# A two-layer streaming encoder step on eight cores: the sliding-window attention redone by chunk

## The chip, the cores and the metric

The program runs on the eight NeuronCores of one Trainium2 chip. Each core takes 128 of the 1,024 prompt tokens with a halo of 64, the 16 meta tokens, and one of eight sample streams of 16 tokens: 224 token columns in the first layer, 144 in the second. The metric is device time in microseconds of the slowest core.

## What is computed

The changed part is the attention of the second layer. Queries of 16 heads (64 wide, 4 heads to a key/value head) see the keys of their own chunk of 64 tokens and of the chunk before it, 16 pinned meta keys, and a learned sink per head that takes part in the softmax but has no value row:

```python
s_meta = jnp.einsum('bnqkgd,bjkd->bkgnqj', q, k_meta).astype(jnp.float32) * scale
s_loc = jnp.einsum('bnqkgd,bnjkd->bkgnqj', q, kb).astype(jnp.float32) * scale
...
p = jax.nn.softmax(jnp.concatenate([s_meta, s_loc, sink], axis=-1), axis=-1)
return p[..., :META], p[..., META:-1]
...
out = (jnp.einsum('bkgnqj,bjkd->bnqkgd', p_meta, v_meta.astype(jnp.float32))
       + jnp.einsum('bkgnqj,bnjkd->bnqkgd', p_loc, vb.astype(jnp.float32)))
return out.reshape(B, S, B_Q_HEADS * B_HEAD_DIM).astype(xn.dtype) @ w_o
```

Ahead of it stand a matrix-memory layer, its FFN, and the shared key/value projection with rotary encoding; behind it the output projection, an FFN and a final norm. All is fp32 in accuracy: each weight block is split in a high and a low fp32r part.

## The kernel before

**The weight stream.** Every weight is a block of 128x1024 fp32 (512 KB), in one fixed order: `... gu0` (44 blocks), `dn0` (22), `kk` (2), `vv` (2), `q1` (8), `o1` (8), `gu1` (44), `dn1` (22). The sync queue (SP) loads blocks into four `raw` buffers, and issues block i when the low part of block i-4 is done. ACT rounds a block to `ring_hi` (L386), DVE subtracts to get `ring_lo` (L1147), six ring slots deep. `split_to(up_to(p + AHEAD))` in the programs of ACT and DVE says how far the splits have gone at that place of the program; `AHEAD` is 5. Each engine runs its instructions in the order in which they are written, so a split that waits for DMA, or for the other engine, holds everything behind it on its engine.

**A weight group.** `wide` (L793, L794) multiplies one block with the high and low parts of the activations in 16 matmuls. `group` runs eight of these pairs into one of four PSUM banks. `bank_free` waits until the bank's former result is read.

**Entry to the attention.** The residual groups of `dn0` produce `xb` (input of keys and values) and `xa` (input of queries). PE then runs `kk` 0 and 1, the norm's statistics (`stats`), 48 matmuls for `vv`, and two rotary swaps of the keys (L1030). ACT takes the square roots (`roots`, L402 and L405), DVE the reciprocals.

**The attention loop** runs over i = 0 to 12. At step i, PE runs q group i, the rotary swap of group i-1, `values` of item i-4, `scores` of item i-2 and `probs_t` (transposes) of item i-3. An item is a pair of heads (0 to 7), or 8, the sample tokens; the order is 0 to 6, 8, 7. `scores` makes for each head a mask matmul (L1050, 208 columns) and a 64-row fp32 matmul (L1051, 208 columns) in a bank of its own. DVE takes the maxima (L1570), folds in the sinks in two tiny steps (L1577, L1580) and later adds the sink's exponential (L1587) and takes the reciprocal. ACT runs the exponentials (L614) with sums, copies transposed probabilities out (L631, L632) and rounds the result (L641). POOL multiplies with the rotary cosine, adds (L719), and normalises the first six items (L319). After the last q group come the steps that have no q group; then the `o1` groups start when all nine items are in `xb`.

**Behind it.** `residual` on DVE does for each `o1` group: two adds from PSUM (L1468, L1471), the low part of the group before (L1152), and the split of a block five further on (L1147). The first `gu1` group needs all eight.

## Time and profile before

| | |
|---|---|
| three runs | 643.65, 646.92, 647.43 us; median 646.92 |
| profiled execution | 647.89 us; span 646.1 us on core 4, the slowest |
| spans of the eight cores | 635.5 to 646.1 us |
| TensorE, its weight loads | busy 603.6 us (93%), 552.1 us (85%) |
| VectorE (DVE), ScalarE (ACT), GpSimd (POOL) | 444.8, 360.0, 71.4 us |
| chain that ended last | PE 66%, DMA 13%, DVE 13% |
| DMA | 113.04 MB, 175 GB/s on average |

The page divides the span into 40 slices of 16.15 us. TensorE is full nearly everywhere except at the end of the attention, where the granted clock drops and the DMA rate falls to zero:

| slice from (us) | 420 | 436 | 452 | 468 | 485 | 501 |
|---|---|---|---|---|---|---|
| PE busy, tenths | 9 | 9 | 8 | 8 | 9 | 9 |
| PE clock, tenths | 9 | 9 | 6 | 6 | 9 | 9 |
| GB/s | 165 | 117 | 46 | 27 | 249 | 207 |

### The profile page before, as it was taken

What the parts mean: (1) busy time and instruction counts of PE and PEld (TensorE: products, weight loads), DVE (VectorE), ACT (ScalarE), POOL (GpSimd) and SP (SyncE); (2) the same over time, 40 slices, a digit from 0 to 9 for tenths busy, and PEclk for the clock granted to TensorE, in tenths of its full rate; (3) what the DMA queues carried; (4) which work ended last, traced back from release to release, by engine and by line L of the source; (5) the groups of instructions that cost most, each with busy time, mean ns of one, the idle gap of its engine ahead of it and who ended that gap; (6) DMA issues with size and microseconds to landing.
All of it is one profiled execution on the core that took longest, in us unless ns stands there. A gap on an engine that the chain in (4) does not pass through costs nothing.

```text
span 646.1 us, 10444 instructions; the slowest of 8 cores (635.5 to 646.1 us)
## 1 busy us (share of the span) xinstructions
PE 603.6 (93%) x3973; PEld 552.1 (85%) x3973; DVE 444.8 (69%) x834; ACT 360.0 (56%) x695; POOL 71.4 (11%) x88
## 2 busy tenths in 40 slices
PE   2899999999998999999999999899889999988995
PEld 2799988887876798999999999887579998987995
DVE  4672898734446785879986677766528788887674
ACT  3456654543243474667765565665437766666563
POOL 0040000500002330000000111143003000000121
PEclk9999999999998999999999999999669999999898
DMA  5887248423420189777867567753108787877881
GB/s 148 244 276 230 98 137 253 129 87 112 131 66 0 59 198 182 226 226 223 239 212 220 153 207 224 200 165 117 46 27 249 207 245 227 252 226 229 233 251 42
DMA packets 31450, 113.04 MB, mean 175 GB/s; under 512 B 3528, under 2 KB 3992, under 8 KB 31400
## 3 DMA queue, kind: packets, MB, share of 16 engines
q1 hardware_dynamic: 31256, 111.84, 59.1%
q8 instruction: 32, 0.52, 0.4%
q10 hardware_dynamic: 144, 0.53, 0.3%
q14 instruction: 18, 0.15, 0.1%
HBM read 110.25 MB, written 2.33 MB: 174 GB/s over the span
## 4 chain that ended last, share of the span: by engine, by line
PE 66%; DMA 13%; DVE 13%; ACT 3%; issue 3%; SPq 1%; POOL 0%; DVEq 0%; ACTq 0%
PE psum L793 27%; PE psum L794 12%; DMA raw<-in_weights 11%; PE psum L745 6%; PE psum L746 6%; PE psum L747 6%; DVE ring_lo L1147 6%; PE psum L1051 1%; DMA raw<-in_xt 1%; PE psum L1070 1%; PE psum L1050 1%; DMA raw<-in_xm 1%; DVE hid L1244 1%; DVE hid L1506 1%; ACT ring_hi L386 1%
## 5 line engine op out<-in xcount | busy, mean ns | idle before, releaser
L386 ACT ACTIVATE ring_hi<-raw 128x1024 fp32r<-128x1024 f32 x193 | 201.7, 1055 | 125.4 <-DMA raw<-in_weights 80.4
L1147 DVE TENSOR_TENSOR ring_lo<-raw,ring_hi 128x1024 fp32r<-128x1024 f32 x193 | 235.1, 1228 | 46.0 <-ACT ring_hi L386 45.9
L793 PE MATMUL psum<-xa,ring_hi 128*128 128x448 f32 (+1 forms) x864 | 247.6, 361 | 8.5 <-DVE hid L1244 4.7
L794 PE MATMUL psum<-xa,ring_lo 128*128 128x224 f32 (+1 forms) x864 | 214.6, 248 | 0.0
L793 PEld LDWEIGHTS psum<-xa,ring_hi 128*128 128x128 f32 x864 | 162.2, 188 | 18.6 <-DVE hid L1244 6.2
L794 PEld LDWEIGHTS psum<-xa,ring_lo 128*128 128x128 f32 x864 | 165.3, 191 | 0.0
L793 PE MATMUL psum<-hid_hl,ring_hi 128*128 128x448 f32 (+1 forms) x352 | 102.2, 365 | 2.8 <-DVE hid_hl L1514 2.2
L794 PE MATMUL psum<-hid_hl,ring_lo 128*128 128x224 f32 (+1 forms) x352 | 88.2, 251 | 0.0
L793 PEld LDWEIGHTS psum<-hid_hl,ring_hi 128*128 128x128 f32 x352 | 68.2, 194 | 6.2 <-DVE hid_hl L1514 2.6
L794 PEld LDWEIGHTS psum<-hid_hl,ring_lo 128*128 128x128 f32 x352 | 69.3, 197 | 0.0
L745 PE MATMUL psum<-wk_hi,ring_hi 128*128 128x264 f32 x112 | 33.9, 303 | 14.3 <-DVE wk_lo L1179 11.0
L1244 DVE TENSOR_TENSOR gate_n<-gate_n,psum 128x224 f32<-128x224 f32 (+1 forms) x60 | 20.6, 343 | 38.2 <-ACT gate_n L455 37.9
L793 PE MATMUL psum<-xb,ring_hi 128*128 128x448 f32 (+1 forms) x144 | 43.8, 377 | 1.6 <-DVE xb L1152 0.7
L674 POOL TENSOR_TENSOR square_sum<-square_sum,squares 128x224 f32<-128x224 f32 (+1 forms) x30 | 33.8, 1128 | 79.2 <-ACT squares L395 78.3
L455 ACT ACTIVATE gate_n<-psum 128x224 f32<-128x224 f32 (+1 forms) x60 | 18.8, 313 | 37.1 <-PE psum L794 37.1
L794 PE MATMUL psum<-xb,ring_lo 128*128 128x224 f32 (+1 forms) x144 | 36.9, 256 | 0.0
L672 POOL COPY square_sum<-squares 128x224 f32<-128x224 f32 (+1 forms) x5 | 3.4, 689 | 292.6 <-ACT squares L395 292.6
L745 PEld LDWEIGHTS psum<-wk_hi,ring_hi 128*128 128x128 f32 x112 | 22.7, 203 | 15.0 <-issue 10.9
L746 PE MATMUL psum<-wk_lo,ring_hi 128*128 128x264 f32 x112 | 33.3, 297 | 0.0
L747 PE MATMUL psum<-wk_hi,ring_lo 128*128 128x264 f32 x112 | 33.3, 297 | 0.0
L793 PEld LDWEIGHTS psum<-xb,ring_hi 128*128 128x128 f32 x144 | 28.6, 198 | 4.0 <-DVE xb L1152 1.4
L794 PEld LDWEIGHTS psum<-xb,ring_lo 128*128 128x128 f32 x144 | 29.1, 202 | 0.0
(300 smaller groups left out, 892.9 us busy)
## 6 DMA issues: line engine op xcount, KB each, us to landing
raw<-in_weights SPq DMA_DIRECT2D x184, 512.0 KB, 4.9
x_stats<-in_x_rows SPq DMA_DIRECT2D x7, 512.0 KB, 6.8
raw<-in_xm SPq DMA_DIRECT2D x7, 512.0 KB, 5.5
raw<-in_xt SPq DMA_DIRECT2D x6, 512.0 KB, 7.4
h<-in_h SPq DMA_DIRECT2D x1, 896.0 KB, 10.8
small<-in_small SPq DMA_DIRECT2D x1, 842.5 KB, 8.0
y<-y SPq DMA_DIRECT2D x2, 288.0 KB, 2.2
c_sample<-in_cs_in ACTq DMA_DIRECT2D x1, 514.0 KB, 3.6
```

The costliest lines, as they stand in the source:

```text
L386: act.activation(hi, x, ACT.Copy).then_inc(w_hi, 1)
L455: act.activation(dst, psum[:, bank, 0:N0 - c0], ACT.Copy).then_inc(first_d, 1)
L674: pool.tensor_tensor(acc[:, c0:N0], acc[:, c0:N0], sq[:, j % 2, c0:N0], ALU.add).then_inc(sum_done, 1)
L745: pe.matmul(out, wh, xh, start=first, stop=False)
L746: pe.matmul(out, wh, xl, start=False, stop=False)
L747: return pe.matmul(out, wl, xh, start=False, stop=last)
L793: pe.matmul(out[:, 0:2 * n], hi, x[:, k, :, c0:N0], start=first, stop=False)
L794: return pe.matmul(out[:, 0:n], lo, x[:, k, 0, c0:N0], start=False, stop=last)
L1050: pe.matmul(out, row_hi[:], mask_hi[:], start=True, stop=False)
L1051: m = pe.matmul(out, q1[r, z, 0:OWN], k1[r, b, 0:KEYS], start=False, stop=True)
L1147: dve.tensor_tensor(lo, x, hi.bitcast(F32), ALU.subtract).then_inc(w_lo, 1)
L1244: dve.tensor_tensor(dst, dst, psum[:, bank, n:2 * n], ALU.add).then_inc(done, 1)
```

## The change

- **Scores by chunk.** Queries are stored block-diagonally (`q_diag`): for each of the two chunks, a 128x128 matrix with the first head in rows 0 to 63 and the second in rows 64 to 127. One 128-row fp32 matmul per chunk over 144 keys (the two visible chunks and the meta keys) replaces one 64-row matmul per head over all 208. One fp32r matmul of 292 columns over 34 rows writes sink and mask for both chunks into the same bank; column 0 is the sink, so a single maximum, exponential and sum cover it. The small sink steps of DVE and ACT go. q carries the scale -1/8, the maxima become minima. The sample item is built in the same way.
- **Keys and values.** k is added by DVE (one part) and POOL (three) into chunk layout, q by DVE (rows 64 to 127) and POOL (rows 0 to 63) together. `values` becomes three matmuls per head: meta (32 rows, 128 columns) and two chunks (128 rows, 64 columns). Meta tokens are copied behind the sample tokens in `xb` (POOL), and ACT and DVE write v with two extra copies on ACT.
- **Constant rows.** Two small loads and POOL casts, written between its sums for the first FFN and for `kv`, build the sink and mask rows; four memsets stand there too. DVE and ACT lose their preparations.
- **Order.** Each q group is cut in two halves of eight matmuls, with swap and `values` between them and `scores`, `probs_t` behind the second. The lag of `scores` shrinks from two steps to one. ACT does rotary part and weight split first, then exponentials, then `probs_out`. An Exp of one column, with its table load, follows the roots. The first four `o1` groups run k = 0 to 6 as filler around the last `values`, then k = 7 of all four.
- **Outputs.** k and v go out as they now lie in SBUF (four transfers on SP in place of two), and the host puts them in order.

The core of the diff:

```diff
-            split_to(up_to(AT["kk", 1] + AHEAD))
-            for j in range(N_KK):
-                rope_first(j, G_KK + j, 0, (used, AT["kk", j] + 1))
+            rope_first(0, G_KK, 0, (used, AT["kk", 0] + 1), 1.0)
+            split_to(up_to(AT["kk", 0] + AHEAD))
+            rope_first(1, G_KK + 1, 0, (used, AT["kk", 1] + 1), 1.0)
             roots(2, 0)
-            split_to(up_to(AT["vv", 1] + AHEAD))
+            act.activation(warm[:], epsc[:], ACT.Exp)
+            split_to(up_to(AT["vv", 0] + AHEAD))
...
+            act.wait_ge(v1_dve, 2)
+            act.activation(vm[64:VBN, :], vs[64:VBN, :], ACT.Copy, scale=field("meta_rows")[64:VBN, :]).then_inc(v1_act, 1)
+            rope_first(N_KK, G_Q1, OWN0, (used, AT["q1", 0] + 1), -SCORE_SCALE)
...
+            for i in range(1, N_Q1):
+                rope_first(N_KK + i, G_Q1 + i, OWN0, (used, AT["q1", i] + 1), -SCORE_SCALE)
+                split_to(up_to(AT["q1", i] + AHEAD))
+                exponentials(i - 1)
+                if i >= 2:
+                    probs_out(i - 2)
+                    attn_round(i - 2)
...
+                    pe.matmul(psum[:, score_bank(n), 0:ROWS_M], srow[0:LO_ROW + 2, z, :], mrow[0:LO_ROW + 2, :], start=True, stop=True)
+                    for c in range(2):
+                        m = pe.matmul(x[:, c, 1:], qb[:, z % 4, c, :], kb[:, z // GROUP, c, :], start=False, stop=True,
+                                      skip_group_check=True)
...
+            for s in range(N_Q1):
+                q_half(s, 0)
+                if s:
+                    swap_halves(N_KK + s - 1, (G_Q1 + s - 1) % 4, 2 * N1, N1)
+                if s >= 3:
+                    values(s - 3)
+                q_half(s, 1)
+                if s:
+                    scores(s - 1)
+                if s >= 2:
+                    probs_t(s - 2)
...
+            pe.wait_ge(x_lo[5], N_ITEM - 1)
+            for j in range(4):
+                bank_free(G_O1 + j)
+                ready(AT["o1", j])
+                o_part(j, range(KD - 1))
                 if j == 0:
+                    values(8)
+            pe.wait_ge(x_lo[5], N_ITEM)
+            for j in range(4):
+                o_part(j, (KD - 1,)).then_inc(used, 1)
```

On ACT, from the end of `dn0` to the first q group, the order before was (`ring_hi` is a weight split, the four are `vv` 1 and `q1` 0 to 2):

```order
L386 ACTIVATE ring_hi<-raw 128x1024 x4
L455 ACTIVATE rope_t<-psum 128x224 x2
L402 ACTIVATE rms<-psum,eps 128x224
L405 ACTIVATE rms_col<-psum,eps 112x2
L386 ACTIVATE ring_hi<-raw 128x1024 x2
L455 ACTIVATE rope_t<-psum 128x144
```

and is now, at the same place:

```order
L399 ACTIVATE ring_hi<-raw 128x1024
L618 ACTIVATE rope_t<-psum 128x224
L417 ACTIVATE rms<-psum,eps 128x224
L423 ACTIVATE rms_col<-psum,eps 128x1
L424 ACTIVATE rms_col<-psum,eps 96x1
L624 ACT_TABLE_LOAD
L624 ACTIVATE warm<-eps 128x1
L399 ACTIVATE ring_hi<-raw 128x1024 x2
L656 ACTIVATE v_chunks<-psum,rstd_col 128x256
```

The split of `q1` 2 has moved from before the rotary parts to behind the roots and the table load. On DVE, in the same place, nothing has moved: four splits still stand ahead of the keys' rotary sums (before, then after):

```order
L1147 TENSOR_TENSOR ring_lo<-raw,ring_hi 128x1024 x4
L1244 TENSOR_TENSOR rope_t<-rope_t,psum 128x224 x2
L1157 RECIPROCAL rstd<-rms 128x224
L1159 RECIPROCAL rstd_col<-rms_col 112x2
L1544 TENSOR_TENSOR cos_r<-small,rstd 128x224
```

```order
L1235 TENSOR_TENSOR ring_lo<-raw,ring_hi 128x1024 x4
L1620 SCALAR_TENSOR_TENSOR rope_t<-psum,rope_t 128x224 x2
L1245 RECIPROCAL rstd<-rms 128x224
L1249 RECIPROCAL rstd_col<-rms_col 128x1
L1250 RECIPROCAL rstd_col<-rms_col 96x1
L1638 TENSOR_TENSOR cos_r<-small,rstd 128x224
```

So the last of those four is the one that ACT now delivers later. On PE, what stands between two q groups in the middle of the loop, before (swap, values, scores, transposes):

```order
L1030 MATMUL psum<-rope_t,small 128x144
L1086 MATMUL psum<-probs_t,v_tm 64x128
L1087 MATMUL psum<-probs_t,v_tm 64x128
L1086 MATMUL psum<-probs_t,v_tm 64x128
L1087 MATMUL psum<-probs_t,v_tm 64x128
L1050 MATMUL psum<-mask_hi,row_hi 128x208
L1051 MATMUL psum<-k_t,q_t 128x208
L1050 MATMUL psum<-mask_hi,row_hi 128x208
L1051 MATMUL psum<-k_t,q_t 128x208
L1070 MATMUL psum<-small,probs_b 112x128 x2
L1070 MATMUL psum<-small,probs_b 96x128 x2
```

and now, from the swap in the middle of one group to the transposes behind it (the q half is four such pairs):

```order
L1067 MATMUL psum<-rope_t,small 128x144
L1152 MATMUL psum<-probs_t,v_meta 64x128
L1155 MATMUL psum<-probs_t,v_chunks 64x64 x2
L1152 MATMUL psum<-probs_t,v_meta 64x128
L1155 MATMUL psum<-probs_t,v_chunks 64x64 x2
L840 MATMUL psum<-xa,ring_hi 128x288
L841 MATMUL psum<-xa,ring_lo 128x144
...
L1119 MATMUL psum<-mask_rows,sink_rows 128x292
L1121 MATMUL psum<-k_chunks,q_diag 128x144 x2
L1137 MATMUL psum<-small,probs_b 128x128 x2
L1137 MATMUL psum<-small,probs_b 32x128 x2
```

Three matmuls take the place of four for an item's scores, six that of four for its values, and half a q group now stands between them.

## Rows read from the trace of the kernel before

**Rows 1.** Page: span of the profiled core.
```profile
span 646.1 us, 10444 instructions; the slowest of 8 cores (635.5 to 646.1 us)
```

**Rows 2.** Stretches (window by window): length, PE, PEld, DVE, ACT, POOL busy, clock, DMA share, GB/s.
```profile
450.20:475.60 25.40, 20.79 (x120) 13.53 (x118) 10.28 (x37) 10.46 (x43) 3.14 (x5) 0.63 0.13 42
495.60:600.00 104.40, 97.07 (x750) 94.48 (x750) 84.09 (x160) 68.00 (x139) 0.00 (x0) 0.98 0.81 237
595.00:600.00 5.00, 3.46 (x15) 3.29 (x16) 3.68 (x8) 2.53 (x4) 0.00 (x0) 0.67 0.74 277
```

**Rows 3.** Timeline of PE at the entry: start us, us, line, tiles, [idle before].
```profile
412.43 0.35 PE L745 MATMUL psum<-ring_hi,xb 128*112 128x256 f32 x1
...
418.11 0.92 PE L1030 MATMUL psum<-rope_t,small 128*128 128x224 f32 x4
420.28 0.40 PE L793 MATMUL psum<-xa,ring_hi 128*128 128x288 f32 x1 [1.25 <-DVE rope_b L1539]
```

**Rows 4.** Timeline of ACT at the entry.
```profile
412.95 0.25 ACT L405 ACTIVATE rms_col<-psum,eps 112x2 f32<-112x2 f32 x1
...
428.21 1.28 ACT L614 ACT_TABLE_LOAD   x1
```

**Rows 5.** Timeline of DVE at the entry.
```profile
413.54 0.68 DVE L1244 TENSOR_TENSOR rope_t<-rope_t,psum 128x224 f32<-128x224 f32 x2
...
418.67 1.25 DVE L1147 TENSOR_TENSOR ring_lo<-raw,ring_hi 128x1024 fp32r<-128x1024 f32 x1 [0.97 <-ACT ring_hi L386]
...
420.44 0.86 DVE L1552 TENSOR_SCALAR v_tm<-psum,rstd_col 112x256 f32<-112x256 f32 x2
```

**Rows 6.** Timeline of PE: one step of the attention loop.
```profile
438.07 0.38 PE L793 MATMUL psum<-xa,ring_hi 128*128 128x288 f32 x1
...
440.08 0.45 PE L1030 MATMUL psum<-rope_t,small 128*128 128x144 f32 x2
440.46 0.45 PE L1086 MATMUL psum<-probs_t,v_tm 112*64 112x128 f32 x4
...
441.06 0.36 PE L1050 MATMUL psum<-mask_hi,row_hi 2*128 2x208 f32 x1
441.35 0.62 PE L1051 MATMUL psum<-k_t,q_t 64*128 64x208 f32 x2
...
442.73 0.65 PE L1070 MATMUL psum<-small,probs_b 128*112 128x128 f32 x4
443.13 0.38 PE L793 MATMUL psum<-xa,ring_hi 128*128 128x288 f32 x1
```

**Rows 7.** Timeline of ACT in the same step.
```profile
438.35 0.38 ACT L631 ACTIVATE probs_t<-psum 112x256 f32<-112x256 f32 x1 [1.65 <-PE psum L1070]
...
438.89 0.43 ACT L614 ACTIVATE probs_b<-psum,softmax_stats 128x208 f32<-128x208 f32 x1
...
440.55 1.05 ACT L386 ACTIVATE ring_hi<-raw 128x1024 fp32r<-128x1024 f32 x1
```

**Rows 8.** Timeline of DVE: the row maxima of one step.
```profile
442.84 0.59 DVE L1570 TENSOR_REDUCE softmax_stats<-psum 128x2 f32<-128x416 f32 x1 [0.75 <-PE psum L1051]
```

**Rows 9.** Timeline of POOL: before the last residual, and in that step.
```profile
359.43 0.85 POOL L672 COPY square_sum<-squares 128x224 f32<-128x224 f32 x1 [122.82 <-ACT squares L395]
...
440.38 0.88 POOL L319 TENSOR_TENSOR probs_b<-probs_b,softmax_stats 128x416 f32<-128x416 f32 x1 [3.23 <-DVE softmax_stats L1589]
```

**Rows 10.** Timeline of PE in the tail of the attention.
```profile
469.15 0.47 PE L1094 MATMUL psum<-probs_s_t,v_tm 16*64 16x64 f32 x2
...
475.65 0.61 PE L793 MATMUL psum<-xb,ring_hi 128*128 128x288 f32 x1 [0.71 <-DVE xb L1595]
```

**Rows 11.** Timeline of DVE behind the attention.
```profile
479.59 0.30 DVE L1468 TENSOR_TENSOR h<-h,psum 128x144 f32<-128x144 f32 x1 [3.99 <-PE psum L794]
...
482.94 1.22 DVE L1147 TENSOR_TENSOR ring_lo<-raw,ring_hi 128x1024 fp32r<-128x1024 f32 x1
...
484.91 1.22 DVE L1147 TENSOR_TENSOR ring_lo<-raw,ring_hi 128x1024 fp32r<-128x1024 f32 x1
```

More of the change, by code:

```diff
@@ L637, in attn_round @@
+                w = 32 if ITEMS[n] < 8 else TS
+                act.activation(pt[0:rows, n % 2, 0:256], psum[0:rows, 6, 0:256], ACT.Copy).then_inc(pte, 1)
+                act.activation(pt[64:64 + w, n % 2, 256:512], psum[0:w, 6, 256:512], ACT.Copy).then_inc(pte, 1)
             def attn_round(n):
-                z, pv = STEPS[n], psum[:, 7, 0:P]
+                z, pv = ITEMS[n], psum[:, 7, 0:P]
                 act.wait_ge(pvd, n + 1)
@@ L1015, in _, with swap_halves @@
             stats(2, 4, 0)
+            def swap_halves(n, bank, at_col, w):
+                pe.wait_ge(rope_sum, n + 1)
+                pe.matmul(psum[:, bank, at_col:at_col + w], field("swap"), rt[:, n % 2, 0:w], start=True, stop=True).then_inc(swapped, 1)
             banks = [bank_free(G_VV), bank_free(G_VV + 1)]
+            pe.wait_ge(dup_x, 1)
             for b in range(N_VV):
@@ L1075, in probs_t @@
                 m.then_inc(ptd, 1)
             def values(n):
-                z = STEPS[n]
+                z, p = ITEMS[n], pt[:, n % 2, :]
                 pe.wait_ge(pte, 2 * n + 2)
+                if n == 0:
+                    pe.wait_ge(v1_act, 3)
                 if n:
                     pe.wait_ge(x_lo[5], n)
-                if z < 8:
-                    for u in range(2):
+                for u in range(2):
+                    out = psum[64 * u:64 * u + 64, 7, 0:P]
+                    if z < 8:
@@ L1096, in values @@
-                m.then_inc(pvd, 1)
-            for i in range(N_ATT):
-                if i < N_Q1:
-                    group(G_Q1 + i, AT["q1", i], xa, 4 if i == 0 else None, OWN0)
-                if 0 <= i - 1 < N_Q1:
-                    swap_halves(N_KK + i - 1, (G_Q1 + i - 1) % 4, 2 * N1, N1)
-                if at_step(i - 4):
-                    values(i - 4)
-                for n in abreast(i - 2)[0:1]:
-                    scores(n)
-                if at_step(i - 3):
-                    probs_t(i - 3)
-                for n in abreast(i - 2)[1:]:
-                    scores(n)
@@ new lines, in _, with o_part @@
+            probs_t(6)
+            scores(7)
+            scores(8)
+            values(6)
+            probs_t(7)
+            probs_t(8)
+            values(7)
+            def o_part(j, ks_):
+                hi, lo = blocks(AT["o1", j], P)
+                for k in ks_:
+                    m = wide(psum[:, (G_O1 + j) % 4, :], hi[:, k, :], lo[:, k, :], xb, k, OWN0, k == 0, k == KD - 1)
+                return m
+            pe.wait_ge(x_lo[5], N_ITEM - 1)
[3 more added lines that the diff above has]
+                o_part(j, range(KD - 1))
+                if j == 0:
+                    values(8)
@@ L1116, in _ @@
+            pe.wait_ge(x_lo[5], N_ITEM)
+            for j in range(4):
+                o_part(j, (KD - 1,)).then_inc(used, 1)
+            for j in range(4, N_O1):
                 group(G_O1 + j, AT["o1", j], xb, None, OWN0)
```

495 lines of the change are left out of this document (272 added, 223 removed).

## The prediction, made before the changed kernel ran

> **What bounds the kernel now.** I read the page first: the span is 646.1 us [rows 1], and the time of that execution is 647.89 us, so 1.8 us lie outside the span; it is 1.0 us above the median of the runs. Then the stretches. From the end of the last q group (450.2) to the first `o1` matmul (475.6) PE's mean clock is 0.63 and 42 GB/s are moved [rows 2]: the stretch begins at full clock (2.4 GHz) and goes on at half (1.2 GHz). x us of 25.4 at full clock give a mean of 0.63 for x = 6.6, so the clock falls some 6.5 us after the last q group. From 495.6 to 600, 237 GB/s flow and PE is busy 97.07 of 104.4 us [rows 2]. There a 512 KB block (0.524 MB) takes 2.2 us by DMA, and 16 q- or gu-matmuls take 2.0 us (from 438.07 to 440.08, [rows 6]): the second layer's FFN goes at the pace of the stream. The stream cannot restart before DVE splits a block behind the first `o1` group, since all buffers are full in the tail. So the term that decides is **when the first `o1` group is complete**, because the stream, and DVE's chain, hang on it: 479.6 now [rows 11]. Behind it DVE goes on at 1.97 us a group (482.94 to 484.91, [rows 11]), which is as slow as PE, and the remaining time is a constant as long as both shift together.
>
> **Scores, values, transposes on PE, per item.** Before, a step is 5.06 us (438.07 to 443.13): q group 2.01, swap 0.38, values 0.60, scores 1.67, transposes 0.40 [rows 6]. A mask matmul is 0.29, so an fp32 score matmul of 208 columns is 1.67/2 - 0.29 = 0.54. Now: one mask matmul of 292 columns, 0.29 plus 84 columns at 2.4 per ns, 0.32; two fp32 matmuls of 144 columns over 128 rows. The swap is exactly such a matmul, 0.38 [rows 6]; scaled down from L1051 it would be 0.44. Scores cost 1.08 to 1.20; I take 1.08, since the swap has the shape. That saves 0.6 an item. Values: 256 columns per head as before, but six matmuls for four. If they overlap as now, 0.60. The sample's 64-column values, which change between 80 and 16 rows, took 0.47 each at half clock [rows 10], so about 0.2 at full: six of them 1.2. I take the middle, 0.9, as two of the six change rows. Transposes: still four, 0.40. PE then needs 2.0 + 0.38 + 1.08 + 0.40 + 0.9 = 4.8 us a step, against 5.06.
>
> The Trainium skill says (TensorE: Matmul & The Clock Gate, Part 2: What happens when you issue a matmul) that a weight load is pulled ahead of a running matmul only where their row groups don't conflict. By that rule the 32-row meta matmul between 128-row ones loads in the open: values would cost nearer 1.2 than 0.6, and a step 5.1. The L1094 row agrees in direction; no row has exactly this mix.
>
> **But the step is now a chain over ACT.** The exponentials stand ahead of `probs_out`, which the values in the middle of the next group need. From the start of an item's scores: scores 1.08, drain 0.1, minima 0.46 (L1570 takes 0.59 for 416 columns [rows 8]; for 290 it would be 0.41 in proportion, and I leave some fixed part), two exponentials with their sums 0.8 (0.43 each now [rows 7], 63 columns shorter), `probs_out` 0.65 (0.54 to its successor, 438.35 to 438.89 [rows 7], plus the second's drain), semaphores 0.1: values start 3.15 us after the scores. On PE alone they could start after 1.08 + 0.40 + 1.0 + 0.38 = 2.86. So a step lasts 3.15 + 0.9 + 1.0 = 5.05 us: the whole PE gain is waited away. ACT's split of 1.05 [rows 7] fits while DVE has no maxima yet. POOL's normalise shrinks from 0.88 [rows 9] to about 0.7, and lies with its q addition inside the step.
>
> **Entry.** The keys' rotary sums on DVE wait for four splits, and the high part of the last, `q1` 2, now follows roots and table load on ACT. Roots end at 413.2 [rows 4], 0.1 more for the extra column; the table load takes 1.28 (it stood at 428.21, hidden, [rows 4]); then the tiny Exp 0.1, the high part 1.05, the low part 1.2 (1.25 at 418.67, [rows 5]), and the sum 0.35: PE's first swap can start at 417.3. Its first half of `vv` ends at 412.43 + 2.84 = 415.3 (48 matmuls from 412.43 to 418.11, [rows 3]), so PE waits 2.0. With swap 0.46, second half 2.84 and swap 0.46 q group 0 starts at 421.1; before it was 420.28, behind a 1.25 wait for the sine that goes away [rows 3]. Cost 0.8. Next, PE's swap of q 0 needs ACT's rotary part, which stands behind a copy that waits for both v columns of DVE. Before, DVE went from 413.54 to 421.3 (420.44 + 0.86) with that chain [rows 5]. It now starts 3.4 later, has no 0.97 wait for a split, but 0.6 for the k additions and about 0.8 waiting for POOL's cosines, which start when the tables are there: 425.1. Copy, rotary part and sum on ACT and DVE, 0.3 each: 426.0. PE has run one and a half q groups by 424.1 and waits 1.9. Scores of item 0 follow one step behind, not two, so nothing covers split (1.05 + 1.2), sine 0.3 and the additions 0.8: PE waits 1.5 again, and about 1.0 at the next. Sum at the entry 0.8 + 1.9 + 1.5 + 1.0 = 5.2.
>
> **End of the loop.** PE's work up to the end of q 7: 8 groups 16.1, 7 swaps 2.5, 5 values 4.5, 6 scores 6.5, 5 transposes 2.0 = 31.6, plus 4.4 of waits at the entry and 5 waits of 0.3: q 7 ends at 421.1 + 37.5 = 458.6. It was 450.2, but with one score and two values fewer done.
>
> **Tail.** From there: scores 6, transposes 5, swap, values 5 start at +3.15, end at +4.05; transposes 6, the sample scores (about 1.0), scores 7 take it to +6.6, where the clock falls if it does as before. At half clock: values 6 1.7, transposes 0.9 and, behind `probs_out` again, 1.0, with 0.8 of waiting, the sample's values 8 x 0.40 = 3.2 [rows 10], rounding on ACT and DVE 0.7: +15.2. The first `o1` filler starts at 473.8, 1.8 earlier than 475.65 [rows 10]. Now the price of the filler: group 0 isn't complete when its seven pairs are done. It needs 7 pairs at half clock (3.2), `values` (8) 1.7, three times seven pairs at 0.25 (5.2) and one pair: 10.4 us, against 3.95 before (475.65 to 479.6). It is complete at **484.2**, 4.6 later than 479.6. PE has then four groups nearly done, but DVE takes them one by one at 1.97, splits between, so nothing is regained; PE waits in front of `gu1`, and the stream restarts 4.6 us later.
>
> **What costs nothing.** POOL's memsets and casts: it is idle for 122.8 us ahead of 359.43 [rows 9]; by 0.88 for 416 columns three casts of 1280 take 8 us and the rest a few more. Uncovered they would cost some 10 us at `dn0`. The copies for the meta tokens run during `kk` 1. Four output transfers in place of two go out near 495, with 64-byte pieces among them: 0 to 1 us of stream, I take 0.4.
>
> **Sum.** 647.9 + 4.6 + 0.4 = 652.9 us against its own execution; the median lies 1.0 lower, so **652 us**, 0.8% above. This is within 1%, which is about what a measurement of this kernel can tell from no change.
>
> **Rivals.**
> (a) *The clock holds in the tail*, as dense halves run until 458.6 and `o1` fillers come early. Then the tail to the fillers is 11.7 in place of 15.2 and the fillers 8.1 in place of 10.4: group 0 complete at 478.4, 1.2 earlier than now; with values at 0.6, another 3 us. 640 to 647, say 645. For it: after q 7 there are 15 us without dense work where there were 25. Against: that is still more than twice the 6.5 after which it fell [rows 2]. Chance 0.22. This is the side of faster.
> (b) *The clock falls at the entry.* PE waits 6.4 us between 415.3 and 433. From 595 to 600 it was busy 3.46 of 5 us and the mean clock fell to 0.67 [rows 2]; between 424 and 429 it will be busy under 2. At half clock the two or three steps there lose 1 to 1.5 us each: 3 to 5 us more, 655 to 660. It decides if PE's waits at the swap of q 0 and scores 0 are both over 1 us. Chance 0.25.
> (c) *The late first group is not passed on*: the stream has slack, and PE, which is four groups ahead, decides. It would be done with `o1` at about 492.7, as now 493.7; about 647. For it: PE is full up to 520. Against: 237 GB/s from 495.6 on. Chance 0.13.
> The forecast, 648 to 656: 0.40.
>
> **How the numbers follow.** Two thirds of the forecast's case and all of (c) lie within 1% (640.5 to 653.4), as does most of (a): 0.26 + 0.13 + 0.17 = 0.56, rounded to 0.54. Slower by over 1%: 0.14 of the forecast and 0.21 of (b): 0.34. Faster by over 1%: the end of (a) and what I overlook: 0.12. The range takes (a) from 642 and (b) to 660.
>
> **What would show it.** In the profile after: PE idle near 2 us ahead of the first rotary swap, released by DVE's `rope_t`, and again ahead of the swap of q 0; a step of 5.0 to 5.1 us with a wait of about 0.3 for ACT's `probs_t`; values of 0.9; q 7 ending near 458; half clock from about 465 to 479; DVE's first `o1` add near 484 and an idle PE ahead of `gu1`. Steps below 4.8 us, a first add before 480, or a DMA rate after 500 that is not near 237 GB/s would make it wrong.

## The result and the profile after

The changed kernel takes 662.63 us (median of four runs, 657.39 to 665.81) against 646.92 for the kernel before on the same chip (median of three runs; a fourth, at 699.94, fell in a slower state that some executions of any kernel show, and is left out): a ratio of 1.0247 (95% interval 1.0196 to 1.0297). A second set gave 1.0229 (1.0201 to 1.0258), so the changed kernel is slower by some 2.3%. The forecast was 652, at most 660. The profiled execution took 659.49 us, its span is 657.7 us on core 5, 11.6 us above [rows 1]; the eight cores lie between 645.8 and 657.7 us.

TensorE by stretches, core 5 (from, to; length; busy us of PE, PEld, DVE, ACT, POOL, each with its count; granted clock; DMA share; GB/s):

```profile
420.00:425.00 5.00, 2.40 (x16) 2.06 (x14) 3.31 (x5) 1.85 (x3) 1.66 (x2) 0.90 0.41 136
425.00:430.00 5.00, 3.62 (x15) 3.33 (x15) 2.98 (x8) 2.07 (x6) 1.16 (x3) 0.50 0.31 107
430.00:435.00 5.00, 4.49 (x31) 3.93 (x30) 3.30 (x9) 2.72 (x8) 2.17 (x5) 0.91 0.32 105
...
480.00:485.00 5.00, 5.00 (x22) 4.25 (x22) 0.00 (x0) 0.00 (x0) 0.00 (x0) 0.50 0.00 0
485.00:490.00 5.00, 5.00 (x25) 4.70 (x23) 0.29 (x1) 1.22 (x2) 0.00 (x0) 0.50 0.02 3
490.00:495.00 5.00, 5.00 (x34) 4.96 (x32) 0.54 (x3) 0.00 (x0) 0.00 (x0) 0.77 0.00 0
...
505.00:510.00 5.00, 1.75 (x7) 1.25 (x8) 4.14 (x9) 4.65 (x10) 2.04 (x2) 0.94 0.92 254
510.00:515.00 5.00, 5.00 (x23) 5.00 (x23) 3.28 (x5) 3.48 (x6) 0.00 (x0) 0.50 0.91 302
...
520.00:580.00 60.00, 60.00 (x489) 60.00 (x488) 51.25 (x101) 40.34 (x84) 0.00 (x0) 1.00 0.80 239
```

These answer to [rows 2]. The clock is at half three times: at the entry (0.50 from 425 to 430), from 465 to about 492, and once more at 510, behind TensorE's waits of 505 to 510. From 480 to 492 VectorE, ScalarE and the DMA all but stand still while TensorE works at half clock.

The timeline of TensorE, at the entry and at one step of the loop (start, duration, line, out<-in; in brackets its idle time and what ended it), beside [rows 3] and [rows 6]:

```profile
413.86 0.65 PE L1067 MATMUL psum<-rope_t,small 128*128 128x224 f32 x2 [1.91 <-DVE rope_t L1620]
...
423.20 0.51 PE L1067 MATMUL psum<-rope_t,small 128*128 128x144 f32 x2 [2.60 <-DVE rope_t L1620]
...
426.44 0.58 PE L1119 MATMUL psum<-mask_rows,sink_rows 34*128 34x292 f32 x1 [1.38 <-POOL q_sample L326]
...
437.57 0.40 PE L1119 MATMUL psum<-mask_rows,sink_rows 34*128 34x292 f32 x1
437.89 0.76 PE L1121 MATMUL psum<-k_chunks,q_diag 128*128 128x144 f32 x4
438.49 0.60 PE L1137 MATMUL psum<-small,probs_b 128*128 128x128 f32 x4
...
440.74 0.43 PE L1152 MATMUL psum<-probs_t,v_meta 32*64 32x128 f32 x2 [0.42 <-ACT probs_t L644]
441.10 0.45 PE L1155 MATMUL psum<-probs_t,v_chunks 128*64 128x64 f32 x4
441.48 0.43 PE L1152 MATMUL psum<-probs_t,v_meta 32*64 32x128 f32 x2
441.83 0.45 PE L1155 MATMUL psum<-probs_t,v_chunks 128*64 128x64 f32 x4
442.21 0.40 PE L840 MATMUL psum<-xa,ring_hi 128*128 128x288 f32 x1
...
443.34 0.40 PE L1119 MATMUL psum<-mask_rows,sink_rows 34*128 34x292 f32 x1
```

A step is 5.77 us (437.57 to 443.34) where it was 5.06. Scores are cheap, 0.92 (to 438.49) where 1.08 was forecast, but values take 1.47 (440.74 to 442.21) in place of 0.60. ScalarE in that step, beside [rows 7]; the two exponentials stand ahead of `probs_out` (L643, L644):

```profile
439.19 0.39 ACT L634 ACTIVATE probs_b<-psum,softmax_stats 128x145 f32<-128x145 f32 x1 [0.19 <-DVE softmax_stats L1657]
...
439.56 0.37 ACT L634 ACTIVATE probs_b<-psum,softmax_stats 128x145 f32<-128x145 f32 x1
...
439.92 0.38 ACT L643 ACTIVATE probs_t<-psum 128x256 f32<-128x256 f32 x1
440.32 0.37 ACT L644 ACTIVATE probs_t<-psum 32x256 f32<-32x256 f32 x1
```

Items are counted from here on by their place in the order, as in the code: the sample tokens stand at place 7, and `values(8)`, also called `values` of item 8, is the last pair of heads. The tail on TensorE, beside [rows 10]: `values` of item 5, where the clock falls (0.43 us, then 0.67 for a piece that takes 0.45), the first filler, `values` of item 8, and the waits ahead of `gu1` groups:

```profile
464.57 0.43 PE L1152 MATMUL psum<-probs_t,v_meta 32*64 32x128 f32 x2
464.93 0.67 PE L1155 MATMUL psum<-probs_t,v_chunks 128*64 128x64 f32 x4
...
479.96 0.61 PE L840 MATMUL psum<-xb,ring_hi 128*128 128x288 f32 x1 [0.69 <-DVE xb L1670]
...
483.33 0.69 PE L1152 MATMUL psum<-probs_t,v_meta 32*64 32x128 f32 x2
...
504.96 0.40 PE L840 MATMUL psum<-xa,ring_hi 128*128 128x288 f32 x1 [0.75 <-DVE xa L1240]
506.93 0.40 PE L840 MATMUL psum<-xa,ring_hi 128*128 128x288 f32 x1 [1.50 <-DVE xa L1240]
508.89 0.40 PE L840 MATMUL psum<-xa,ring_hi 128*128 128x288 f32 x1 [1.50 <-DVE xa L1240]
```

And VectorE, which takes the `o1` groups, beside [rows 11]:

```profile
494.43 0.31 DVE L1559 TENSOR_TENSOR h<-h,psum 128x144 f32<-128x144 f32 x1 [7.92 <-PE psum L841]
...
496.12 0.30 DVE L1559 TENSOR_TENSOR h<-h,psum 128x144 f32<-128x144 f32 x1
...
498.09 0.30 DVE L1559 TENSOR_TENSOR h<-h,psum 128x144 f32<-128x144 f32 x1
```

The profiled cores reach the attention at times that differ by up to 4 us between executions, so in what follows places are counted **from the first matmul of the norm's statistics** (410.95 before, 407.40 after). By that count the first `o1` add comes at 68.6 before and at 87.0 after, 18.4 later; at the end of the span 15.2 of them are left (235.15 and 250.30), and 11.6 show in the spans, as this core began 3.5 earlier. In the second profile of the changed kernel the first add comes at 87.0 again, and 12.0 are left at the end (247.10), so some 3 us behind the add vary from execution to execution.

### The profile page after: what moved, and what is told of

The parts are those of the page before. It is cut to its first block, busy times and chain, and to the rows that moved or that the text cites. A ratio compares the mean times of both kernels' runs of the same rounds, so it can differ in the third digit from the quotient of the medians.

```text
span 657.7 us, 10488 instructions; the slowest of 8 cores (645.8 to 657.7 us)
## 1 busy us (share of the span) xinstructions
PE 612.2 (93%) x3983; PEld 563.5 (86%) x3983; DVE 450.3 (68%) x819; ACT 362.6 (55%) x688; POOL 84.6 (13%) x109
## 4 chain that ended last, share of the span: by engine, by line
PE 77%; DVE 10%; DMA 5%; ACT 4%; issue 2%; POOL 1%; DVEq 0%; SPq 0%; POOLq 0%; ACTq 0%
PE psum L840 34%; PE psum L841 15%; PE psum L790 6%; PE psum L791 6%; PE psum L792 6%; DMA raw<-in_weights 4%; DVE ring_lo L1235 3%; PE psum L1155 1%; PE psum L1152 1%; PE psum L1121 1%; DMA raw<-in_xt 1%; ACT ring_hi L399 1%; ACT probs_b L634 1%; PE psum L1137 0%; PE psum L1119 0%
## 5 line engine op out<-in xcount | busy, mean ns | idle before, releaser
L840 PE MATMUL psum<-xa,ring_hi 128*128 128x448 f32 (+1 forms) x864 | 251.6, 365 | 6.5 <-DVE xa L1240 4.0
L840 PEld LDWEIGHTS psum<-xa,ring_hi 128*128 128x128 f32 x864 | 165.0, 191 | 14.9 <-DVE xa L1240 4.7
L841 PEld LDWEIGHTS psum<-xa,ring_lo 128*128 128x128 f32 x864 | 168.0, 194 | 0.0
L841 PEld LDWEIGHTS psum<-hid_hl,ring_lo 128*128 128x128 f32 x352 | 69.5, 198 | 0.0
L840 PE MATMUL psum<-xb,ring_hi 128*128 128x448 f32 (+1 forms) x144 | 46.2, 391 | 1.0 <-DVE xb L1670 0.7
L840 PEld LDWEIGHTS psum<-xb,ring_hi 128*128 128x128 f32 x144 | 30.1, 209 | 3.5 <-DVE xb L1240 0.9
L841 PEld LDWEIGHTS psum<-xb,ring_lo 128*128 128x128 f32 x144 | 30.5, 211 | 0.0
```

The source lines that it names most:

```text
L840: pe.matmul(out[:, 0:2 * n], hi, x[:, k, :, c0:N0], start=first, stop=False)
L841: return pe.matmul(out[:, 0:n], lo, x[:, k, 0, c0:N0], start=False, stop=last)
```

## The experiments

The ratio is to the kernel before, with its 95% interval. "q 7" is the start of the scores behind the last q group (before: the end of that group), "o1" the first `o1` matmul, "add" the first `o1` add; all in us from the statistics, on the slowest core of the profiled execution. The eight cores of one execution differ: the first add lies at 65.6 to 68.6 before, and at 81.5 to 88.0 on the 16 cores of the changed kernel's two profiles, mostly by when the clock falls and comes back. "Best" is the version with the three undoings and the other order of values, together with what its line adds.

| kernel | q 7 | o1 | add | ratio |
|---|---|---|---|---|
| before | 39.3 | 64.7 | 68.6 | 1 |
| changed | 53.3 | 72.6 | 87.0 | 1.0247 (1.0196 to 1.0297) |
| changed, again | 53.3 | 72.6 | 87.0 | 1.0229 (1.0201 to 1.0258) |
| no filler | 54.2 | 76.9 | 80.9 | 1.0149 (1.0112 to 1.0186) |
| filler for one group | 54.2 | 73.4 | 80.8 | 1.0173 (1.0149 to 1.0197) |
| entry as before | 49.7 | 68.2 | 82.0 | 1.0167 (1.0141 to 1.0193) |
| ScalarE's entry alone as before | 52.5 | 71.5 | 84.8 | 1.0210 (1.0175 to 1.0244) |
| `probs_out` first | 51.8 | 69.0 | 82.3 | 1.0191 (1.0167 to 1.0216) |
| other order of values | 50.6 | 67.3 | 79.3 | 1.0116 (1.0084 to 1.0148) |
| three undoings | 48.9 | 69.5 | 73.4 | 1.0044 (1.0021 to 1.0068) |
| and the order of values | 43.5 | 62.9 | 66.8 | 0.9974 (0.9953 to 0.9995) |
| changed, added work in the tail | 53.2 | 70.0 | 83.5 | 1.0215 (1.0176 to 1.0255) |
| changed, more of it | 53.1 | 73.8 | 82.9 | 1.0215 (1.0173 to 1.0256) |
| before, ScalarE's new entry | 44.5 | 69.4 | 73.4 | 1.0073 (1.0051 to 1.0095) |
| best, added work in the tail | 45.1 | 61.5 | 63.8 | 0.9937 (0.9914 to 0.9961) |
| and filler for one group | 46.6 | 61.3 | 65.2 | 0.9931 (0.9904 to 0.9958) |
| best, added work at both places | 43.5 | 61.2 | 65.1 | 0.9909 (0.9875 to 0.9944) |

The add column orders most of the ratios: the changed kernel has its first add 18.4 late and loses 16.0 us (2.47% of 646.9), the one without filler 12.2 and 9.6, the old kernel with the new entry 4.7 and 4.7, the other order of values in the three undoings 1.8 early and gains 1.7. It doesn't order all: the two changed kernels with added work have the first add 3.5 and 4.1 us earlier than the changed kernel, and their ratios agree with its own within the intervals.

### The filler undone, and kept for one group

```diff
-            pe.wait_ge(x_lo[5], N_ITEM - 1)
-            for j in range(4):
-                bank_free(G_O1 + j)
-                ready(AT["o1", j])
-                o_part(j, range(KD - 1))
-                if j == 0:
-                    values(8)
-            pe.wait_ge(x_lo[5], N_ITEM)
-            for j in range(4):
-                o_part(j, (KD - 1,)).then_inc(used, 1)
-            for j in range(4, N_O1):
+            values(8)
+            for j in range(N_O1):
+                if j == 0:
+                    pe.wait_ge(x_lo[5], N_ITEM)
```

> The changed kernel with one thing undone: values of item 8 run first, then eight plain o1 groups one after the other, no halves as filler. The changed kernel is 2.5% above the one before (about 662.6 us). Theory 1 (the filler makes the first finished group late, and the stream and VectorE hang on it): values of item 8 start at 480.0 in place of 483.3, group 0 runs from about 482.4 and is complete at 486.4 in place of 494.4, so the time falls by most of 8 us, to 655 to 658 (ratio 1.013 to 1.017). Theory 2 (the half clock is what costs, until about 12 us after dense work begins, and TensorE has to do the same work anyway): the first add comes at 486 too, but the groups follow at 4 us until 492 or later, the first gu1 group starts when it did, and the time stays within 2 us of 662.6 (ratio 1.021 to 1.028).

The ratio is 1.0149. The distance from the first `o1` matmul to the first add falls from 14.5 to 3.9 us; VectorE without filler:

```profile
488.51 0.30 DVE L1552 TENSOR_TENSOR h<-h,psum 128x144 f32<-128x144 f32 x1 [3.99 <-PE psum L841]
...
491.17 0.30 DVE L1552 TENSOR_TENSOR h<-h,psum 128x144 f32<-128x144 f32 x1 [0.89 <-PE psum L841]
```

TensorE starts `o1` 4.3 us later and yet finishes the first group 6.2 earlier, and the waits ahead of `gu1` are gone:

```profile
485.00:490.00 5.00, 5.00 (x25) 5.00 (x24) 1.46 (x3) 0.95 (x4) 0.12 (x1) 0.52 0.00 0
490.00:495.00 5.00, 5.00 (x43) 5.00 (x42) 4.05 (x9) 3.53 (x7) 1.95 (x3) 1.00 0.50 147
...
505.00:510.00 5.00, 5.00 (x43) 5.00 (x42) 4.01 (x5) 2.94 (x6) 0.00 (x0) 1.00 0.83 265
```

Theory 1 holds, theory 2 falls. The clock is back at about 490, 5.4 us after the first plain group began; with filler it came back 12.3 us after the first filler.

With the filler kept for group 0 (seven pairs, `values` of item 8, the eighth pair, then seven plain groups):

> The changed kernel with the filler kept for group 0 alone: seven of its eight pairs, values of item 8, the eighth pair, then seven plain groups. Theory 1 (late first group): complete at about 487, as without filler, and the time as without filler or up to 1 us less, since TensorE does not stand still before values 8: 655 to 658. Theory 2 (the clock): as the changed kernel, 661 to 664. If filler as such helps but four of them are too many, this is the fastest of the three.

1.0173, the first add as early as without filler: filler for one group neither helps nor hurts by more than the intervals. What costs is the three other groups ahead of the first group's last pair.

### The entry

ScalarE's splits went back ahead of the rotary parts, the one-column Exp behind the first rotary part of q and the split after it; VectorE's v columns ahead of the split of `q1` 4:

```diff
+            split_to(up_to(AT["kk", 1] + AHEAD))
             rope_first(0, G_KK, 0, (used, AT["kk", 0] + 1), 1.0)
-            split_to(up_to(AT["kk", 0] + AHEAD))
             rope_first(1, G_KK + 1, 0, (used, AT["kk", 1] + 1), 1.0)
             roots(2, 0)
-            act.activation(warm[:], epsc[:], ACT.Exp)
...
-            split_to(up_to(AT["vv", 1] + AHEAD))
             dve.wait_ge(used, AT["vv", 1] + 1)
...
             dve.tensor_scalar(vs[64:VBN, :], vb[64:VBN], rstdc[64:VBN, 1:2], None, ALU.mult).then_inc(v1_dve, 1)
+            split_to(up_to(AT["vv", 1] + AHEAD))
```

> The changed kernel with the order at the entry undone: ScalarE does all splits up to q1 2 ahead of the keys' rotary parts, the one-column Exp with its table load stands behind the first rotary part of q, and VectorE writes both v columns ahead of the split of q1 4. Theory A (the entry's waits and the clock that falls there, 0.50 in 425 to 430, shift all that follows): the waits of 1.91 and 2.60 us of TensorE go, the clock stays at 1.0 through 430, q 7 ends 4 to 5 us earlier and the time falls to 657 to 659 (ratio 1.016 to 1.019). Theory B (what is gained at the entry is waited away in front of scores 0, or at the tail): the wait ahead of scores 0 grows from 1.38 to 3 us or more and the time falls by under 2 us.

```profile
422.46 0.51 PE L1067 MATMUL psum<-rope_t,small 128*128 128x144 f32 x2 [1.01 <-DVE rope_t L1620]
...
425.35 0.58 PE L1119 MATMUL psum<-mask_rows,sink_rows 34*128 34x292 f32 x1 [1.43 <-POOL q_sample L326]
```

The wait of 1.91 is gone and that of 2.60 is 1.01; q 7 ends 3.5 us earlier, where 4 to 5 were expected, and the ratio is 1.0167. Theory A, except for the clock, which fell to 0.50 in 425 to 430 all the same. ScalarE's part alone:

> The changed kernel with ScalarE's splits ahead of the keys' rotary parts and the one-column Exp behind the first rotary part of q, but VectorE's v columns left behind the split of q1 4. If ScalarE's order is what cost, this gives all of the 0.8% (ratio 1.014 to 1.018, wait of 1.91 us gone, wait at the swap of q 0 about 1 us). If the v columns matter too, the wait at the swap of q 0 stays at 2 us or more and the ratio is 1.018 to 1.022.

1.0210, the wait at the swap of q 0 2.02: the second case. How the gain divides can't be read from the profiled core: there the clock stood at half for some 12 us of the entry (0.50 in 425 to 435), and q 7 ends only 0.7 us earlier than in the changed kernel. On six other cores of that execution q 7 ends at 50.5 to 51.0, against 53.1 to 54.2 in the changed kernel and 49.7 as the median with both parts undone. So ScalarE's order gives some 3 us at q 7 and the v columns about 1. In the time neither part is clear of the intervals by itself. On the old base ScalarE's order was dearer:

> The kernel before with ScalarE's new order at the entry alone: rotary part of kk 0, split, rotary part of kk 1, roots, one-column Exp with its table load, then the other splits. Theory A (the shorter lag of scores makes the entry's order dear; with the old lag it is covered): TensorE waits 2 us at the first swap and q 0 starts 1 to 2 us later, and the ratio is 1.000 to 1.003. Theory B (it costs the same on any base): 1.006 or more.

```profile
422.47 0.61 PE L794 MATMUL psum<-xa,ring_hi 128*128 128x288 f32 x1 [3.92 <-DVE rope_b L1540]
```

The ratio is 1.0073: theory B, and theory A falls. There TensorE waits 3.92 us ahead of q 0 where it was 1.25 [rows 3], it begins q 0 at half clock (0.61 for a matmul of 0.40), and q 7 ends 5.2 later. The longer lag of scores covers nothing, as the q groups themselves start late.

### `probs_out` ahead of the exponentials

```diff
-                exponentials(i - 1)
                 if i >= 2:
                     probs_out(i - 2)
+                exponentials(i - 1)
+                if i >= 2:
                     attn_round(i - 2)
```

> The changed kernel with ScalarE's probs_out ahead of the exponentials in the loop. Theory A (the chain scores, minima, exponentials, probs_out, values sets the step): TensorE's wait of 0.42 us in front of values goes, a step takes 5.35 in place of 5.77 us, q 7 ends 2 us earlier, and the time falls by about 2 us (ratio 1.020 to 1.023). Theory B (exponentials that start 0.8 us later make the normalised probabilities late): the wait moves to in front of the transposes, the step stays near 5.77 and the time is the same.

Theory A: the step is 5.28 us (scores at 441.85, 447.14, 452.43) and the ratio 1.0191. The gain at the first add, 4.7 us, is larger than expected: 1.5 at q 7, 2.1 from there to the filler (TensorE waits 0.62 ahead of `values` of item 5 in place of 1.41) and 1.2 in the filler.

### The order of the matmuls in values

```diff
-                for u in range(2):
...
-                        pe.matmul(out, vm[64:96, hs], p[64:96, 256:512].rearrange("p (c u q) -> p c u q", c=2, u=2)[:, :, u, :],
-                                  start=True, stop=True)
-                        for c in range(2):
...
+                    for u in range(2):
+                        pe.matmul(psum[64 * u:64 * u + 64, 7, 0:P], vm[64:96, hs_of(u)],
...
+                    for c in range(2):
+                        for u in range(2):
+                            m = pe.matmul(psum[64 * u:64 * u + 64, 7, 64 * c:64 * c + 64], v1[:, c, hs_of(u)],
```

> The changed kernel with the six matmuls of values in another order: both heads' meta parts, then chunk 0 for both heads, then chunk 1. The two heads write different halves of the columns. Theory A (what costs is that matmuls of one head, in the same column half, follow each other and can't overlap): values fall from 1.47 to 0.7 to 1.0 us, the step, which is the chain to values plus values plus half a q group, from 5.77 to 5.0 to 5.3, and the time by 3 to 4 us (ratio 1.019). Theory B (what costs is the change between 32 and 128 rows, and 64-column fp32 matmuls as such): values stay at 1.3 us or more, the step and the time within 0.3% of the changed kernel.

```profile
448.98 0.43 PE L1150 MATMUL psum<-probs_t,v_meta 32*64 32x128 f32 x4 [0.42 <-ACT probs_t L644]
449.35 0.45 PE L1154 MATMUL psum<-probs_t,v_chunks 128*64 128x64 f32 x8
449.73 0.40 PE L840 MATMUL psum<-xa,ring_hi 128*128 128x288 f32 x1
```

Theory A, and clearly: the same instructions take 0.75 us (448.98 to 449.73) instead of 1.47, the step is 5.05, and the ratio 1.0116, the largest gain of any single edit. The weights of one head are 64 columns wide, and the two heads' results stand in partitions 0 to 63 and 64 to 127 of the bank. With the heads in alternation both heads' meta matmuls take 0.37 us together (448.98 to 449.35), as long as one took before (0.36, 440.74 to 441.10), and four chunk matmuls take 0.38, as long as two did. The Trainium skill says (TensorE: Matmul & The Clock Gate, Why this matters for your kernels) that matmuls with narrow weights (M under 128) run concurrently if their outputs stand at partitions that put each in a distinct column group. The trace agrees for the heads in alternation, 0.75 against 1.47.

The order of the heads isn't the whole cause, though. In the kernel before, `values` also runs one head behind the other in the program (L1086, L1087, L1086, L1087), and yet it takes 0.60 us, because there the two heads did overlap: all four records of L1086 begin ahead of the first of L1087, the next row after L1086 in [rows 6].

```profile
440.73 0.40 PE L1087 MATMUL psum<-probs_t,v_tm 96*64 96x128 f32 x4
```

What differs is the rows: 112 and 96 there, both counted from row 0, against 32 (rows 64 to 95) and 128 here. The sample's `values`, head behind head with 80 and 16 rows, took 0.40 each at half clock, one after the other, too [rows 10]. So head behind head is dear where the rows change, and alternation takes the price away. No run changes the rows and keeps the order.

### The undoings together

> The changed kernel as it is, beside the three others of this set: a ratio of 1.020 to 1.030 to the kernel before, since it gave 1.0247 alone. If it comes out near 1.020, the gains of the single undoings (filler 1.0149, entry 1.0167, probs_out 1.0191) are smaller than they look.

The control gives 1.0229, and the three places on its slowest core are those of the first profile to 0.01 us (other cores of the two profiles differ by up to 6.5 us at the first add); by it the single gains are 0.2% smaller.

> The changed kernel with three undoings together: no filler, the entry's order undone, probs_out ahead of the exponentials. Theory A (three places one after the other, each with its own share of the loss): the gains add, 1.0% + 0.8% + 0.55%, and the ratio is 1.000 to 1.006; relative to the norm's statistics the first o1 add comes 6.2 + 5.0 + 4.7 us earlier, at 71 us in place of 87 (before: 68.6). Theory B (they gain on the same wait, or the clock takes it back): ratio 1.009 or more, first add at 76 us or later.

1.0044: theory A, the losses lie one behind the other and add. The first add comes at 73.4 and not at 71, on a core where the entry's clock fell for longer (425 to 435 at 0.50); on core 1 of the same execution, where it didn't fall at the entry, the add comes at 70.5.

> The three undoings and the other order of values. With theory A of the order of values another 3 to 4 us, 0.994 to 1.001, and a step of TensorE of 4.6 to 4.8 us; with theory B the same as the three undoings alone.

0.9974 with a step of 4.87 us, against 5.06 before. The clock did not fall at the entry on the profiled core and on one other; on the remaining six it did. The interval leaves this version 0.05 to 0.5% ahead of the kernel before, so the new scores pay, if little, once nothing waits on them.

### The clock, and work that computes nothing

To hold the clock I added `o1`-shaped matmuls on the queries' input between the small pieces of the tail, into a bank that starts anew behind them:

```diff
+            def keep(n):
+                hi, lo = blocks(AT["o1", 0], P)
+                for k in range(n):
+                    wide(psum[:, G_O1 % 4, :], hi[:, k, :], lo[:, k, :], xa, k, OWN0, True, True)
...
+            keep(2)
             values(5)
+            keep(4)
             probs_t(6)
...
+            keep(3)
             probs_t(7)
```

> The changed kernel with the filler as it is, and work added that computes nothing: some 20 pairs of o1-shaped matmuls on the queries' input, in pieces of two to four pairs between the last scores, transposes and values, into a bank whose group starts anew behind them (5 us of TensorE at full clock). Theory A (the price of the filler is the half clock in the tail: 21 pairs, values and the rest run at 1.2 GHz until 492): the clock stays at 2.4 GHz through 465 to 495, the first o1 add comes 72 to 76 us after the norm's statistics in place of 87, and the ratio falls to 1.003 to 1.010. Theory B (the clock falls anyway, since the small fp32 matmuls set it): 5 to 8 us more in the tail, ratio 1.030 or more.

The ratio is 1.0215, between the theories. On the profiled core the clock held to 479.4 and then fell, 0.6 us into the filler, which ran at half clock as before. Five of the other cores went through the filler at full clock, core 0 among them:

```profile
480.00:485.00 5.00, 5.00 (x41) 4.52 (x42) 0.29 (x1) 1.23 (x2) 0.00 (x0) 1.00 0.01 3
```

On these five the distance from the first filler matmul to the first add is 9.0 us, and 13.5 on the three others.

> The changed kernel with its filler, and more added work in the tail than before: also four pairs between the two halves of the sample's values, and eight instead of three just ahead of the filler (7 us of TensorE in all that compute nothing). If the clock then holds until the filler and through it, 21 pairs take 5.2 us and values of item 8 1.6, and from the first filler matmul to the first o1 add it is 8 us in place of 14.5. Theory A (the filler costs by the half clock): that distance is 7.5 to 9 us, and the time falls below the changed kernel by 0.5 to 1% in spite of the added work, ratio 1.010 to 1.017. Theory B (the order of the filler costs at any clock): even then the first group is late by the three other groups, 3.9 us, and a kernel without filler would be faster; the ratio stays at 1.018 or more.

```profile
475.00:480.00 5.00, 5.00 (x34) 4.36 (x34) 0.29 (x1) 0.45 (x2) 0.00 (x0) 0.84 0.01 3
480.00:485.00 5.00, 5.00 (x35) 4.44 (x34) 0.00 (x0) 0.00 (x0) 0.00 (x0) 0.82 0.00 0
485.00:490.00 5.00, 5.00 (x42) 4.98 (x41) 0.29 (x1) 1.23 (x2) 0.00 (x0) 1.00 0.00 0
```

With the clock mostly full, filler to first add is 9.0 us in place of 14.5 (9.0 to 9.2 on all eight cores): the clock was 5.4 of the filler's excess, and the rest is its order, since 9.0 stands even against the 3.9 of a kernel without filler at half clock. The filler starts 1.3 us later by the added work, and the first add still comes 4.1 us earlier than in the changed kernel. The ratio is 1.0215 all the same: theory B for the time. What took those 4.1 us back was not found. On the version at 0.9974 it is different:

> The version with three undoings and the other order of values (0.9974), with the added work in the tail. If the clock holds, the tail from the end of q 7 to the first o1 add shrinks from 23.3 us (454.2 to 477.5) to 15 to 18, and the ratio is 0.984 to 0.992. If the stream is the bound behind it, the gain is given back by waits for DMA and the ratio stays above 0.994. If the clock falls all the same, 1.003 or more.

0.9937. First `o1` matmul to first add is 2.2 us, q 7 to `o1` 16.4 in place of 19.3. The whole tail is 18.6 us where 15 to 18 was expected. The gain of 0.4% is smaller than expected, and the two intervals just overlap. The clock held in the tail on six of the eight cores.

> The same, with seven pairs of o1 group 0 as filler ahead of values of item 8 (the filler for one group alone). At full clock these seven pairs take 1.75 us and cover the wait for the rounding of item 7; the first group is complete at about the same time or 0.5 us earlier: ratio within 0.2% of the version without.

0.9931: as expected, no difference in time. The first add comes 1.4 us later, on a core where the clock fell for longer at the entry; from q 7 on both take 18.6.

> The version at 0.9937 with seven pairs of added work in step 1 of the loop, three ahead of the swap of q 0 and four ahead of scores 0, in TensorE's waits. If the clock at the entry costs by itself, the granted clock in 425 to 435 goes from 0.50 and 0.83 to 1.0, the masks of the first steps come 5 us apart instead of 5.8 and 5.0, and the ratio falls by 0.1 to 0.3%. If what is won there is waited away behind POOL's and VectorE's additions, the ratio stays within 0.1% of 0.9937.

```diff
+            def keep_early(n):
+
+                hi, lo = blocks(AT["q1", 1], P)
+                for k in range(n):
+                    wide(psum[:, 7, :], hi[:, k, :], lo[:, k, :], xa, k, OWN0, True, True)
...
+                if s == 1:
+                    keep_early(3)
...
+                if s == 1:
+                    keep_early(4)
```

The entry of the version at 0.9937, and then entry and tail with the seven pairs:

```profile
425.00:430.00 5.00, 4.26 (x17) 4.04 (x18) 2.41 (x6) 1.62 (x5) 1.61 (x4) 0.50 0.45 129
```

```profile
425.00:430.00 5.00, 3.67 (x27) 3.21 (x26) 3.75 (x10) 2.54 (x7) 2.39 (x6) 1.00 0.42 143
430.00:435.00 5.00, 4.64 (x39) 3.94 (x40) 3.44 (x8) 2.48 (x9) 1.86 (x5) 1.00 0.40 133
...
465.00:470.00 5.00, 4.88 (x36) 3.86 (x36) 0.29 (x1) 1.03 (x3) 0.00 (x0) 0.90 0.00 0
470.00:475.00 5.00, 5.00 (x29) 4.79 (x28) 0.29 (x1) 1.22 (x2) 0.00 (x0) 0.50 0.02 3
475.00:480.00 5.00, 5.00 (x39) 5.00 (x39) 3.72 (x8) 2.91 (x6) 1.19 (x2) 0.91 0.13 21
```

With seven pairs in the waits of step 1 the clock stays full at the entry on all eight cores, and q 7 ends at 43.5 on each. Without them, in the three profiles with the same entry and the same loop (0.9974, 0.9937, 0.9931), it fell on 17 of 24 cores; q 7 ends at 43.5 on the seven others and at 44.0 to 46.7 on the 17. So the pairs hold the clock, and its fall costs 0.5 to 3.2 us at q 7. The ratio is 0.9909; the interval overlaps that of the version without. On six of the eight cores the tail's clock fell after all (at 469.0 on the profiled one), so the added work holds it in the tail on some cores and not on others. This version beats both kernels, by 0.9% (interval 0.6 to 1.2%) and by some 3.2%.

## Why the prediction was wrong

The mechanism that was named as decisive is the one that decided: the time when the first `o1` group is complete, with the changed kernel's losses on the way there. Its size was off: 484.2 was forecast, which is 73.3 after the statistics, and 87.0 came. The 13.8 us between lie in three terms.

1. **Entry to q 7: +5.6** (47.7 forecast, 53.3 measured). q 0 starts at 10.0, 10.2 by the forecast. The waits were forecast at 2.0, 1.9, 1.5 and 1.0 and are 1.91, 2.60, 1.38 and none. The chain over ScalarE from scores to values was forecast at 3.15 (its terms sum to 3.19) and is 3.17. What failed is the step "I take the middle, 0.9" for values: 1.47. With it a step lasts 5.77 and not 5.05; 0.57 of the 0.72 is values, and 0.13 the half q group behind them (1.13, not 1.0). The forecast quoted the price if the loads lay in the open, 1.2, and took a lower number. The rule behind that price (the Trainium skill, TensorE: Matmul & The Clock Gate, Part 2: What happens when you issue a matmul) was quoted too narrowly: the page has a load pulled ahead where the row groups don't conflict, or where it goes to the background weight buffer. The rule pointed the right way, and the measured price is above its 1.2; but the rows alone don't set it either, since with the heads in alternation the same mix of 32 and 128 rows takes 0.75 and the step is 5.05. Head behind head together with the change of rows is what cost. Five steps of 0.72 are 3.6 us, the rest is the entry with its clock.
2. **q 7 to the first filler: +4.1** (15.2 and 19.3). The clock fell 4.3 us after q 7 (the pair of rows at 464.57 and 464.93 on TensorE takes 0.43 and then 0.67 us), not 6.5, so the transposes of item 6, the sample's scores and the scores of the last pair took 4.9 us (465.52 to 470.45) where 2.5 was forecast. `values` of item 5 took 1.68 in place of 0.9, and at half clock `values` of item 6 take 2.47 (470.45 to 472.92) where 1.7 was forecast: the same term again, twice 0.8. (The terms of the tail as the forecast lists them sum to 14.9 and not to 15.2.)
3. **Filler to first add: +4.1** (10.4 and 14.5). The price of the filler was seen, but with "it is half until about 479" the last pieces were priced at full clock: the three groups and the last pair took 8.6 us and not 5.5, and `values` of item 8 2.47 and not 1.7. The clock came back at about 492, 6.4 us after `values` of item 8 in the middle of the filler (483.33 to 485.8); that these small matmuls kept it down fits the rows, but no run moves them alone.

Rival (b), the clock that falls at the entry, did happen, on top of the rest, on all 16 cores of the two profiles. Its cost on this kernel was not measured; on the best version it was 0.5 to 3.2 us by core, instead of 3 to 5. Rival (a) fell: the clock did not hold in the tail. Rival (c) fell too: of 18.4 us at the first add 15.2 are left at the end, and 12.0 in the second profile. Some is won back where TensorE is busy for 60.00 of 60 us from 520 on; before it was busy for 55.60 there:

```profile
520.00:580.00 60.00, 55.60 (x433) 53.70 (x432) 49.19 (x96) 38.75 (x82) 0.00 (x0) 1.00 0.82 236
```

That POOL's constant rows cost nothing was not tested by a run; the sum behind them starts at 356.45, before at 359.43 [rows 9], on a core that was 3.5 us early.

The range was too narrow because its ends came from rivals one at a time. A term between 0.6 and 1.2 that is paid in each of eight items, in the last ones at half clock, deserved its upper end in the range, and even 1.2 lies below the 1.47 that came.

## What to carry to other kernels

Filler must not stand in front of the result that others wait for: seven of eight pairs of four groups ahead of the first group's last pair made the first result 6 us later, although TensorE started 4 us sooner. Small matmuls whose weights are 64 columns wide and whose rows differ belong in alternation between the two halves, not grouped by head. In a loop whose step is a chain over three engines, price each engine's order by what the next one waits for (`probs_out` before the exponentials), not by its own load.

## What the runs showed of the chip

- Six fp32 matmuls with weights 64 columns wide, of 32 and 128 rows, take 1.47 us in the order AAABBB of the two heads and 0.75 in ABABAB. Four of 112 and 96 rows take 0.60 us in the order AABB, with the heads overlapped all the same.
- The clock came back to 2.4 GHz 5.4 to 6.4 us after plain `o1` groups began (eight cores of the kernel without filler), but 8.6 to 12.6 us after the filler began, with the six matmuls of `values` in its midst (16 cores of the changed kernel), though TensorE was busy for 5.00 of 5 us from 480 on.
- The clock can fall under a TensorE that is always busy: in the kernel with added work it fell at 479.4 with 5.00 of 5 us busy, 1.4 us behind eight small matmuls of the sample's values. On five other cores of that execution it stood at 1.00 through the filler.
- With waits of TensorE of only 1.01 and 1.43 us at the entry, the clock still stood at 0.50 in 425 to 430; with seven pairs of work that compute nothing in the waits of that step it stayed at 1.00 on all eight cores, where without them it fell on 17 of 24.
- The same order of ScalarE at the entry costs 4.7 us at the first add on the old kernel and 2.2 on the new one (84.8 against 87.0), on the slowest core of each.
